# Zeroed halves for the local keys, and an earlier transpose of the memory queries

## The edit

Instead of `sk_hi` and `sk_lo`, which hold both key heads on top of each other, there are `window_hi` and `window_lo` with a plane of 128 partitions for each key head: the other head's 64 partitions of a plane are zero. The score products read all 128 partitions of keys and queries. VectorE clears the zero halves with four memsets (two at the start, two after the key projection), and the evacuation of the transposed keys takes two instructions of half height on ScalarE and two on VectorE instead of one each. `window_lo` lies in the room that one slot of `raw_tail` takes later, so its load waits for one more unit's scores. The transpose of the memory queries goes from behind the second piece of the first gate to directly behind the first one, ahead of the refill that this piece sets off.

```diff
@@ slot
+            if (u, n) == (9, 0):
+                self.put(piece[:1])
+                self.turn("mq")
+                piece = piece[1:]
             self.put(piece, lag=REFILL_LAG if u >= EARLY_UNITS or n < min(len(pieces) - 1, 2) else None)
-            if (u, n) == (9, 1):
-                self.turn("mq")
@@ buffers
+    window_lo = sb("window_lo", [P, 2, 2 * P], F32R, on=queries)
-    sk_hi, sk_lo = (sb(n, [P, 2 * P], F32R, "right", heads) for n in ("sk_hi", "sk_lo"))
+    window_hi = sb("window_hi", [P, 2, 2 * P], F32R, "right", heads)
@@ SyncE, loads into raw_tail
-                sp.wait_ge(scored, len(UNITS) - 2)
+                sp.wait_ge(scored, len(UNITS) - 1)
                 sp.wait_ge(km_lo_done, 2)
                 sp.wait_ge(turned, made("mq"))
@@ ScalarE, turn
+                if name == "sk":
+                    for kv in range(2):
+                        own = slice(HD * kv, HD * (kv + 1))
+                        last = act.activation(window_hi[own, kv, :], turn_ps[own, n % 2, 0:2 * P], ACT.Copy)
+                    last.then_inc(turn_hi, 1)
+                    continue
@@ VectorE
+        def clear_window(keys_of):
+
+            for kv in range(2):
+                other = slice(HD * (1 - kv), HD * (2 - kv))
+                dve.memset(f32(keys_of[other, kv, :]), 0.0).then_inc(window_cleared, 1)
...
         dve.memset(f32(odd_side[:]), 0.0).then_inc(bias_cleared, 1)
+        clear_window(window_lo)
...
             elif kind == "x_read":
                 dve.wait_ge(k_done, 8)
+                clear_window(window_hi)
...
+                if name == "sk":
+                    for kv in range(2):
+                        own = slice(HD * kv, HD * (kv + 1))
+                        last = dve.tensor_tensor(window_lo[own, kv, :], turn_ps[own, n % 2, 0:2 * P],
+                                                 f32(window_hi[own, kv, :]), ALU.subtract)
+                    last.then_inc(turn_lo, 1)
+                    continue
@@ TensorE, scores of a local unit
                     pe.wait_ge(turn_lo, made("sk"))
-                rows = slice(HD * n, HD * (n + 1))
+                    pe.wait_ge(window_cleared, 4)
                 for j in range(4):
                     out = wide[:, j // 2, 2 * P * (j % 2):2 * P * (j % 2 + 1)]
-                    product(pe, out, sq_hi[rows, j, :], sq_lo[rows, j, :], sk_hi[rows, :], sk_lo[rows, :],
+                    product(pe, out, sq_hi[:, j, :], sq_lo[:, j, :], window_hi[:, n, :], window_lo[:, n, :],
                             start=True, stop=False)
```

More of the change, by code:

```diff
@@ L585, in build_program @@
     sk_kept, sv_hi_done, sv_lo_done = (sem(n) for n in ("sk_kept", "sv_hi_done", "sv_lo_done"))
-    sk_rope, sq_rope = sem("sk_rope"), sem("sq_rope")
+    sk_rope, sq_rope, window_cleared = sem("sk_rope"), sem("sq_rope"), sem("window_cleared")
     scored, maxed, sink_topped, negated = (sem(n) for n in ("scored", "maxed", "sink_topped", "negated"))
@@ L739, in turn_target @@
             return [t[:].rearrange("p a n -> p (a n)") for t in pair]
-        if name == "sk":
-            return sk_hi[:], sk_lo[:]
         if name.startswith("u"):
```

## The program it belongs to

```python
h = rmsnorm(x, g_mix_pre); z = h @ w_in
fq, fk, fv, flog, sq, sk, sv, mq, glog = split(z)
y_fox = fox_attention(fq, fk, fv, log_sigmoid(flog + b_fgate)) @ w_o_fox   # 8 heads x 64, causal
y_swa = swa_sink_attention(rope(sq), rope(sk), sv, sinks) @ w_o_swa        # 8 query heads, 2 key heads x 64
y_mem = memory_cross_attention(mq, rmsnorm(mem, g_mem), w_mem_kv) @ w_o_mem  # 4 heads x 128, 256 tokens
gates = sigmoid(glog + b_branch)
x = x + rmsnorm((gates[0]*y_fox + gates[1]*y_swa + gates[2]*y_mem) @ w_out, g_mix_post)
a, c = split(rmsnorm(x, g_ffn_pre) @ w_ffn_in)
x = x + rmsnorm((silu(a) * c) @ w_ffn_out, g_ffn_post)

# local attention of one block of 128 queries, 256 keys in view
sc = einsum('bnqhgd,bnjhd->bnhgqj', qb, kb) * d ** -0.5; sc = where(valid, sc, -inf)
m = maximum(max(sc), sink); p = exp(sc - m); o = (p / (sum(p) + exp(sink - m))) @ vb
```

## The kernel as it stood

| What | Before |
|---|---|
| time, median of 3 runs | 371.04 us (371.03 to 372.02) |
| the profiled execution: its own time | 371.67 us |
| its span on cores 0 to 7 | 366.2, 367.7, 368.9, 366.9, 368.7, 368.1, 369.6, 366.9 us |
| mean granted TensorE clock, cores 0 to 7 | 0.997, 0.996, 0.993, 0.996, 0.992, 0.994, 0.992, 0.997 |
| core 6, busy: TensorE, VectorE, ScalarE | 353.5 (96%), 294.5 (80%), 250.9 (68%) us |
| core 6, chain that ended last | TensorE 66%, VectorE 18%, issue 5%, ScalarE 4%, DMA 4% |
| core 6, the subtraction that writes `w_lo` from `raw`, 128x1024 | 56 times, 1,245 ns each |

### Profiler output for the unedited kernel

How to read it: one execution, slowest core, us unless ns; L and a number is a source line. 1 busy time by engine, 2 the same in 40 slices (tenths; PEclk the granted TensorE clock), 3 DMA queues, 4 the chain that set the end, 5 groups by cost and what they waited for, 6 DMA issues and landing times.

```text
span 369.6 us, 5307 instructions; the slowest of 8 cores (366.2 to 369.6 us)
## 1 busy us (share of the span) xinstructions
PE 353.5 (96%) x1918; PEld 298.6 (81%) x1918; DVE 294.5 (80%) x362; ACT 250.9 (68%) x365; POOL 51.5 (14%) x57
## 2 busy tenths in 40 slices
PE   8899999999999899999989999988899999999993
PEld 8799998888889789887778886766778888888872
DVE  2754836657768688877989999999999889999993
ACT  2556835545638798876786985854697777777761
POOL 1746800000322310000000051000210000000001
PEclk9999999999999999998999999999999999999998
DMA  5999934623344997857679999999999999999701
GB/s 132 340 298 328 315 125 140 184 78 86 113 172 85 268 336 231 276 171 227 233 220 246 327 313 336 343 317 346 319 321 343 326 320 336 336 327 313 295 1 57
DMA packets 26537, 91.29 MB, mean 247 GB/s; under 512 B 3656, under 2 KB 3912, under 8 KB 26504
## 3 DMA queue, kind: packets, MB, share of 16 engines
q1 hardware_dynamic: 25216, 87.26, 73.9%
q10 hardware_dynamic: 1296, 3.71, 3.6%
HBM read 88.07 MB, written 0.52 MB: 240 GB/s over the span
## 4 chain that ended last, share of the span: by engine, by line
PE 66%; DVE 18%; issue 5%; ACT 4%; DMA 4%; POOL 1%; SPq 0%; DVEq 0%; POOLq 0%; ACTq 0%
DVE w_lo L1068 11%; PE acc L1535 8%; PE acc L1541 8%; PE acc L1538 7%; PE acc L406 5%; PE acc L407 5%; PE acc L408 5%; PE wide L1518 3%; PE wide L1517 3%; PE wide L1523 3%; PE turn_ps L1648 2%; DMA x_in<-in_x_blocks 2%; ACT w_hi L845 2%; DMA raw<-in_weights 2%; PE acc L1598 2%
## 5 line engine op out<-in xcount | busy, mean ns | idle before, releaser
L1068 DVE TENSOR_TENSOR w_lo<-raw,w_hi 128x1024 fp32r<-128x1024 f32 x56 | 68.7, 1245 | 11.4 <-ACT w_hi L845 10.8
L1068 DVE TENSOR_TENSOR w_lo<-raw_keys,w_hi 128x1024 fp32r<-128x1024 f32 x50 | 61.3, 1250 | 4.0 <-ACT w_hi L845 3.2
L845 ACT ACTIVATE w_hi<-raw 128x1024 fp32r<-128x1024 f32 x56 | 57.6, 1055 | 1.7 <-PE pv_ps L1603 0.9
L845 ACT ACTIVATE w_hi<-raw_keys 128x1024 fp32r<-128x1024 f32 x50 | 51.2, 1053 | 1.0 <-PE acc L1541 1.0
L1068 DVE TENSOR_TENSOR w_lo<-raw_heads,w_hi 128x1024 fp32r<-128x1024 f32 x24 | 28.2, 1219 | 1.3 <-ACT w_hi L845 1.1
L1535 PE MATMUL acc<-w_hi,hT_hi 128*128 128x512 f32 x88 | 28.6, 406 | 0.0
L1541 PE MATMUL acc<-w_lo,hT_hi 128*128 128x512 f32 x88 | 27.6, 394 | 0.0
L1538 PE MATMUL acc<-w_hi,hT_lo 128*128 128x512 f32 x84 | 26.4, 396 | 0.0
L406 PE MATMUL acc<-xg,w_hi 128*128 128x512 f32 x64 | 25.4, 397 | 0.0
L407 PE MATMUL acc<-xg,w_hi 128*128 128x512 f32 x64 | 25.1, 393 | 0.0
L408 PE MATMUL acc<-xg,w_lo 128*128 128x512 f32 x64 | 25.1, 392 | 0.0
(11 more groups left out here) (261 smaller groups left out, 873.3 us busy)
## 6 DMA issues: line engine op xcount, KB each, us to landing
raw<-in_weights SPq DMA_DIRECT2D x56, 512.0 KB, 8.7
raw_keys<-in_weights SPq DMA_DIRECT2D x50, 512.0 KB, 17.3
raw_heads<-in_weights SPq DMA_DIRECT2D x24, 512.0 KB, 18.0
raw_tail<-in_weights SPq DMA_DIRECT2D x10, 512.0 KB, 17.8
raw<-in_x_rows SPq DMA_DIRECT2D x8, 512.0 KB, 13.1
x_in<-in_x_blocks SPq DMA_DIRECT2D x5, 512.0 KB, 13.2
x_in<-in_x_blocks SPq DMA_DIRECT2D x6, 256.0 KB, 9.5
gates<-in_b_branch ACTq DMA_DIRECT2D x3, 512.0 KB, 7.9
```

What stands on the lines that cost most here:

```text
L845: act.activation(out, in_, ACT.Copy).then_inc(signal, 1)
L1068: dve.tensor_tensor(out, whole, f32(high), ALU.subtract).then_inc(signal, 1)
```

## Forecast, written ahead of the run

TensorE was taken to bound the kernel up to the local scores, VectorE from 190 us. The sum was 371.0 - 2.0 (scores) - 1.3 (clock) - 0.4 (transpose) + 0.3 (evacuation, memsets) = 367.6 us, range 365.6 to 369.9.

## On the chip

New time over old: 1.0037, so close to no change.

The changed kernel took 1.0037 times the time of the kernel before (95% interval 1.002 to 1.0055), which is 372.4 us on the 371.04 us of before. The forecast was 367.6 us, and 365.6 to 369.9 us as the range: the kernel became slower, not faster.

What follows compares the result with a forecast made beforehand.

Steps and rivals of the forecast that it cites:

- The scores' gain: Local scores at full height: eight query heads save 3.0 us of TensorE, about 2 us of it at the end.
- The clock: Behind the first local unit: full height ends the clock dip, gaining the slowest core some 1.3 us; the least sure term.
- The guess on the old dips: Clock dips behind a local unit, 1.7 us lost on core 6, may be brought on by the half-height stretch.
- The earlier transpose: Memory queries' low part comes ahead of at least one piece's, shortening the memory scores' 1.33 us wait: 0.4 us gained.
- The evacuation: Two more small instructions at the keys' evacuation, with four mostly hidden small memsets: 0.3 us lost.
- The other side: VectorE's backlog swallows the scores' gain, clock dips, reordered splits delay a gate piece 1 to 2 us: 371.9 us; slower 0.03.

## Review

### Why the prediction was wrong

**The main cause.** The faster local scores gave TensorE its 3 us, but VectorE was the engine that set when the next work could start, so TensorE waited 3.41 us for it at 184.4 us, and behind that wait its clock fell to half on five of six profiled cores. Three numbers show it; a dip here is a core with a mean clock below 0.9945, and the mean core span is taken over all cores of the executions that were compared. With matmuls whose results nobody reads put into the wait and nothing else altered, the dips went from 66 of 80 core spans to 2 of 64, and the mean core span fell from 369.06 to 367.79 us. With two thirds of the local score products left out on top of this, VectorE still started the maxima of the second local unit 68.3 us after the first forgetting scores. With VectorE relieved of most of three low parts instead, they started at 66.7 us, TensorE's wait fell to 1.76 us, and the mean core span was 366.47 us. The second cost is the evacuation of the transposed keys: done in two pieces in the kernel before, it held the first local scores up by 0.7 us on every core, the mean core span rose by 0.7 us, and the kernel took 1.0019 times as long (1.0 to 1.0037).

**The scores' gain, counted as 2 us at the end.** The step of 0.85 us for each query head did fall to 0.47 us. What failed is the next step, that VectorE would follow for two thirds of it. The prediction even had the reason in hand (VectorE busy nearly without a gap between 178 and 185 us) and then took off a third, without asking which engine was waiting at the point where the scores are read. It read this stage on core 6, whose clock had dipped behind the first local unit: there the scores were late, and TensorE looked like the limit. But even there VectorE waited only 0.34 us for them:

```profile
185.07 1.22 DVE L1172 TENSOR_REDUCE top<-wide 128x4 f32<-128x1024 f32 x1 [0.34 <-PE wide L1466]
```

On core 0 of the kernel before, without a dip, the maxima of both local units followed a weight's low part without idle time, 1.6 and 0.7 us after the end of the scores. The gain at the end was zero.

**The clock, counted as 1.3 us gained.** The guess on the old dips agrees with the traces: of the 24 profiled cores with half-height scores, over three kernels, 8 had a half clock between 165 and 187 us, behind or within a local unit, and of the 34 undisturbed ones with full-height scores, over five kernels, none had one up to 186 us. What it is in the half-height stretch that brings the dip is not shown. But the term assumed that a dip removed stays away. The shorter scores made a longer wait, and the dip moved behind it: in the kernel before 90 of 176 core spans have a mean clock below 0.9945, in the changed kernel 66 of 80. In the kernel before, the cores below this mark took 1.5 us more than the others (368.35 against 366.80 us on average). A shorter wait is no protection: with the transpose of the memory queries put back, the waits were 2.0 and 1.8 us, and 58 of 64 core spans lay below the mark.
The Trainium skill, "TensorE: Matmul & The Clock Gate", section "HAM oscillation — how this bites in real kernels", describes such a mechanism for matmuls that wait for a DMA: in the wait the clock is lowered, and the next stretch of matmuls starts cold. The traces agree in the main, here with a wait for VectorE: the clock was 0.50 between 187.3 and 190.7 us on core 3, right behind the wait, and full on all eight profiled cores where the wait was filled. But core 0 of the changed kernel waited 3.41 us as well and kept its clock.

**The earlier transpose, counted as 0.4 us gained.** With it alone the kernel took 0.9996 of the time (0.9981 to 1.0011). It started the memory scores 0.7 us sooner, and VectorE took this back before the first output projection, where TensorE waited 0.8 us for a low part instead of 0.3 us. Between 190 and 230 us VectorE is busy for 9.9 to 10 of every 10 us on core 0 of the kernel before, so an order changed on it gives nothing. In the changed kernel the transpose also gathered the waiting in one place: with it put back, the wait was 2.0 and 1.8 us instead of 3.4 us, and the time was the same, 1.0037 (1.001 to 1.0063). The mean core span was 0.5 us lower then, so the earlier transpose may cost that much beside the faster scores; the two were measured in different launches, and no run settles it.

**The evacuation, counted as 0.3 us lost.** The mechanism was right, the size was not: 0.74 us. An instruction over 64 partitions took about as long as one over 128 (0.43 against 0.41 us on VectorE, 0.38 against 0.37 us on ScalarE), so two of them take twice the time, and the transposes that wait for the end of it waited 1.5 us instead of 0.9 us.

**The other side.** The strongest way to a slower kernel was named as the backlog swallowing the gain, the clock dipping all the same and the reordered low parts holding a gate's weights up for 1 to 2 us, for 371.9 us; a slower kernel was given 3 chances in 100. The first two happened, and the time was 372.4 us. The third did not show by itself (0.9996 with the earlier transpose alone); in its place stood the evacuation's 0.7 us, so that the sum came so near is in part luck.

**The sum in hindsight,** an estimate on the mean core span: 367.6 us before; 0.8 us less, since the old dips are gone (90 of 176 cores, 1.5 us each); 0.7 us more for the evacuation; 1.3 us more for the new dips; nothing for the scores. This gives 368.8 us against 369.06 us measured; 0.3 us stay unexplained. The changed kernel and the run that its 1.3 us are taken from were measured in different launches; the kernel before had 367.59 and 367.56 us in two of them.

### What to carry to other kernels

Before counting a faster stage, find the instruction that reads its result and see what released it, on a core whose clock is undisturbed: if its own engine was still at other work, the gain is zero however much of the bounding engine's time it saves. Where one engine is full, time taken from another turns into a wait there, and on TensorE a wait can cost more than itself; filling it, or leaving the slower work where it is, may be the better kernel. Zeroing half the partitions to avoid a switch of height saved TensorE 0.19 us a switch here, but price the writes too: two half-height instructions cost twice one full one.
The Trainium skill, "TensorEngine Tiling (Array Packing)", section "PSUM Bottleneck", warns that with TensorE sped up by tiling, the copies out of PSUM may become the next limit. Here it was likewise the engine that reads the scores from PSUM that set the pace, with its maxima 3.5 us behind the end of the scores; but what kept it busy were the low parts of weights, which it reads from SBUF.

### What the runs showed that was not expected

Matmuls without use shortened the mean core span: 13 of 512 columns in a wait of 3.4 us took 1.27 us off it. Whether the slowest core gains as well lies within the noise (1.0013 of the kernel before, 0.998 to 1.0046, against 1.0037). Their place in time cost nothing, as TensorE still waited 0.41 us behind them.

A full-height matmul between half-height ones cost about 0.19 us at each switch, an estimate from (0.85 - 0.47) / 2, although all had 256 columns. In the kernel before a head's four matmuls took 0.85 us, and in one height they take 0.47 us. Its timeline on core 6 shows that the load of the full-height weights starts together with its matmul, where loads of equal height run ahead:

```profile
169.49 0.28 PE L408 MATMUL wide<-sk_hi,sq_lo 64*128 64x256 f32 x1
...
169.70 0.19 PEld L1466 LDWEIGHTS wide<-band_r,ident_r 128*128 128x128 f32 x1
169.70 0.38 PE L1466 MATMUL wide<-band_r,ident_r 128*128 128x256 f32 x1
```

The Trainium skill, "TensorE: Matmul & The Clock Gate", section "Step-by-step: what each phase is for", says that a weight load is pulled ahead of a running matmul when the row groups don't conflict, or when it goes to the background weight buffer. The rows agree in part: the load that changes the height isn't pulled ahead. But loads of equal height share their row groups and still are: on core 0 of the changed kernel the full-height load of 179.99 us runs 0.10 us ahead of its matmul, beside a full-height matmul that started at 179.99 us. Which of the two conditions decides here, no run shows.
